# Six token tiles of the value projections move the 512 columns of a slot pair, with column sums re-timed

## The diff under test

The two weight buffers are placed as one tile of two parts. The slots `gv` and `v` keep two units each that move one slot's 256 columns (token tiles 0 and 1); the first slot of a pair has six more units (tiles 2 to 7) that move the 512 columns of both slots, with one eviction of 512 columns for `gv` and two of 256 for `v`. VectorE writes the low halves of both slots of a pair one after the other in the iteration of the slot before the pair's second. The column sums 4 and 5 come within slot 2 behind its fourth unit, 6 and 7 after slot 2, and those from 9 on one slot later than before. `tiles_at` is not changed.

```diff
+        self.paired = hi[1] - hi[0] == 8 and lo[1] - lo[0] == 8 and cw == CW
+        if self.paired:
+            self.pair = Halves(core, f"{tag}_w", hi[0], lo[0], [P, 2, KD, cw])
+            self.halves = [Part(self.pair, s) for s in range(2)]
...
+    def tokens_pair(self, nc, pe, bank, x, t, unit):
+
+        self.unit(nc, pe, bank.rearrange("p (s n) -> p s n", s=2), unit, [
+            (v[:, k, t * P:(t + 1) * P], w[:, :, k, :]) for w, v in passes(self.pair, x) for k in range(KD)])
...
-    groups = [("u", COL_U, 2, 4), ("gv", COL_GV, 2, TT), ("f", COL_F, 1, 2), ("v", COL_V, 2, TT), ("qk", 0, 4, 4)]
+    ALONE = 2
+    groups = [("u", COL_U, (4, 4)), ("gv", COL_GV, (TT, ALONE)), ("f", COL_F, (2,)), ("v", COL_V, (TT, ALONE)), ("qk", 0, (4, 4, 4, 4))]
...
+    def moves_pair(kind, c, j):
+
+        return kind in ("gv", "v") and c == 0 and j >= ALONE
+
...
     tiles_at = [[0], [1], [2, 3], [4, 5], [6, 7], [], [8], [9, 10], [11, 12], [13, 14], [15]]
...
-    sums_after = [[], [2, 3], *tiles_at[3:], []]
+    sums_after = [[], [2, 3], [6, 7], [], [], [8], [], *tiles_at[7:]]
+    sums_within = {(1, 1): (0, 1), (2, 3): (4, 5)}
...
             for n in range(len(slots)):
-                if n >= 2:
-                    ring.split_lo(nc.vector, dve, n % 2, n // 2, free_at(n))
-                if n == GV + 2:
-                    variances()
+                split_now = {GV - 1: (GV - 1, GV), GV: (), V - 1: (V - 1, V), V: ()}.get(n, (n,) if n >= 2 else ())
+                for k in split_now:
+                    if k == V:
+                        variances()
+                    ring.split_lo(nc.vector, dve, k % 2, k // 2, free_at(k))
...
                 for j in range(per):
                     at = first[n] + j
-                    if kind in ("gv", "v"):
+                    if moves_pair(kind, c, j):
+                        if j == ALONE:
+                            ring.ready(pe, (n + 1) % 2, (n + 1) // 2)
+                        ring.tokens_pair(nc, pe, core.bank[at % 4], h, j, at)
+                    elif kind in ("gv", "v"):
                         ring.tokens_unit(nc, pe, core.bank[at % 4], n % 2, h, j, at)
...
-                    if n == 1 and j == 1:
-                        column_sums(0)
-                        column_sums(1)
+                    for m in sums_within.get((n, j), ()):
+                        column_sums(m)
```

More of the change, by code:

```diff
@@ L150, in __init__ @@
         self.raw = [core.at(f"{tag}_raw{s}", raw[s], [P, KD, cw]) for s in range(2)]
-        self.halves = [Halves(core, f"{tag}_w{s}", hi[s], lo[s], [P, KD, cw]) for s in range(2)]
+        self.paired = hi[1] - hi[0] == 8 and lo[1] - lo[0] == 8 and cw == CW
+        if self.paired:
+            self.pair = Halves(core, f"{tag}_w", hi[0], lo[0], [P, 2, KD, cw])
+            self.halves = [Part(self.pair, s) for s in range(2)]
+        else:
+            self.halves = [Halves(core, f"{tag}_w{s}", hi[s], lo[s], [P, KD, cw]) for s in range(2)]
         self.loaded = core.sems(f"{tag}_loaded", 2, lasting)
@@ L706, in front @@
         core.sem(f"gm_{n}") for n in ("multiplied", "summed", "gates_ready", "gates_turned", "rows_ready"))
-    groups = [("u", COL_U, 2, 4), ("gv", COL_GV, 2, TT), ("f", COL_F, 1, 2), ("v", COL_V, 2, TT), ("qk", 0, 4, 4)]
-    slots = [(kind, col + CW * c, c, per) for kind, col, n, per in groups for c in range(n)]
+    ALONE = 2
+    groups = [("u", COL_U, (4, 4)), ("gv", COL_GV, (TT, ALONE)), ("f", COL_F, (2,)), ("v", COL_V, (TT, ALONE)), ("qk", 0, (4, 4, 4, 4))]
+    slots = [(kind, col + CW * c, c, per) for kind, col, pers in groups for c, per in enumerate(pers)]
     first = [sum(slot[3] for slot in slots[:n]) for n in range(len(slots) + 1)]
-    at_slot = {kind: [n for n, slot in enumerate(slots) if slot[0] == kind][-1] for kind, _, _, _ in groups}
+    at_slot = {kind: [n for n, slot in enumerate(slots) if slot[0] == kind][-1] for kind, _, _ in groups}
+    def moves_pair(kind, c, j):
+        return kind in ("gv", "v") and c == 0 and j >= ALONE
     GV, F, V, LAST = at_slot["gv"], at_slot["f"], at_slot["v"], len(slots) - 1
@@ L1482, in _ @@
                     bank = core.bank[at % 4]
-                    if kind == "gv":
+                    if moves_pair(kind, c, j):
+                        if kind == "gv":
+                            ins = nc.scalar.activation(gv[:, j, :], bank[:], ACT.Gelu_apprx_tanh)
+                        else:
+                            for part in range(2):
+                                heads = slice(4 * ((part + n) % 2), 4 * ((part + n) % 2) + 4)
+                                ins = nc.scalar.activation(v[:, heads, j, :], bank[:, part * CW:(part + 1) * CW].rearrange(
+                                    "p (a d) -> p a d", a=4), ACT.Copy)
+                    elif kind == "gv":
                         ins = nc.scalar.activation(gv[:, j, c * CW:(c + 1) * CW], bank[:, 0:CW], ACT.Gelu_apprx_tanh)
```

## What the kernel has to compute

```python
mod = jax.nn.silu(c) @ w_mod[l] + b_mod[l]                 # 6 x 1024 columns
sh1, sc1, g1, sh2, sc2, g2 = jnp.split(mod, 6, axis=-1)
h = modulate(rmsnorm(x, norm1_g[l]), sh1, sc1)
proj = h @ w_in[l]
q, k, v, f_logit, z, gate_a, gate_b = jnp.split(proj, SPLIT_POINTS, axis=-1)
log_f = jax.nn.log_sigmoid(f_logit + b_forget[l])
y_a = fox_attention(q, k, v, log_f)
y_b = gmlp_spatial_gating(jax.nn.gelu(z), ln_v_g[l], w_spatial[l], b_spatial[l])
...
x = x + g2[:, None, :] * peer(h2, w_query[l], sub_keys[l], expert_u[l], expert_v[l])
return rmsnorm(x, final_g)
```

## Baseline

| | before |
|---|---|
| time, median of 3 runs | 3000.59 us (2993.35 to 3004.34) |
| time of the profiled execution | 3002.01 us |
| its span | 3000.3 us |
| granted TensorE clock, mean | 0.985 of full speed |
| PE busy | 2868.0 us (96%) |
| PE weight load busy | 2549.3 us (85%) |
| DVE busy | 2439.9 us (81%) |
| ACT busy | 1120.1 us (37%) |
| POOL busy | 1231.7 us (41%) |

### Profiler output for the unedited kernel

One profiled execution on the slowest core, in us unless ns is written; L12 is line 12 of the kernel. 1 busy time (PEld: TensorE's weight loads), 2 busy tenths in 40 slices (PEclk: granted clock), 3 DMA queues, 4 the chain that ended last, 5 costly groups with the idle time before them and its releaser, 6 DMA issues.

```text
span 3000.3 us, 49349 instructions
## 1 busy us (share of the span) xinstructions
PE 2868.0 (96%) x16755; PEld 2549.3 (85%) x16755; DVE 2439.9 (81%) x4626; ACT 1120.1 (37%) x2221; POOL 1231.7 (41%) x977
## 2 busy tenths in 40 slices
PE   6999999999999989989999999999999999999995
PEld 4998888788788879978888889889889988888884
DVE  6455666675589989969999989989988989998997
ACT  6221445523356645533323333333332333332322
POOL 0001000010178810026666656655656556565561
PEclk9999999999999989999999999999999999999998
DMA  6436444243311028889999999989999999999995
GB/s 249 157 118 197 118 121 120 95 141 138 106 43 49 31 73 258 264 303 359 361 354 369 371 337 354 336 327 353 361 333 345 352 345 356 372 359 349 355 354 207
DMA packets 347113, 764.35 MB, mean 255 GB/s; under 512 B 21116, under 2 KB 176856, under 8 KB 341472
## 3 DMA queue, kind: packets, MB, share of 16 engines
q0 software_dynamic: 115712, 419.48, 37.1%
q1 hardware_dynamic: 223040, 338.93, 33.5%
q10 hardware_dynamic: 8224, 4.19, 0.5%
HBM read 688.49 MB, written 74.03 MB: 254 GB/s over the span
## 4 chain that ended last, share of the span: by engine, by line
PE 38%; DVE 7%; issue 6%; PEld 5%; DMA 4%; POOL 1%; DVEq 1%; ACT 0%; PEldq 0%; POOLq 0%; ACTq 0%
PE psum L2554 19%; PE psum L2547 19%; DMA ex_v_row<-in_expert_v,ex_row 3%; PEld psum L1728 3%; PEld psum L2239 2%; DVE ex_u_row L2788 2%; DVE acc L2797 2%; DMA ex_u_row<-in_expert_u,ex_row 1%; DVE h_lo L2779 1%; POOL ex_u_row L2504 1%; DVE ex_v_lo L2783 1%; POOL ex_v_row L2504 0%; DVEq L2863 0%; DVE acc L2854 0%; DVE fi_xs L3010 0%
## 5 line engine op out<-in xcount | busy, mean ns | idle before, releaser
L2504 POOL DMA_INDIRECT ex_u_row<-in_expert_u,ex_row x384 | 422.5, 1100 | 721.1 <-DVE ex_dot L2788 428.5
L2504 POOL DMA_INDIRECT ex_v_row<-in_expert_v,ex_row x384 | 537.9, 1401 | 152.8 <-issue 110.7
L2797 DVE SCALAR_TENSOR_TENSOR acc<-ex_v_row,ex_coef,acc 128x1024 f32<-128x1024 f32 x384 | 492.2, 1282 | 46.5 <-DMA ex_v_row<-in_expert_v,ex_row 46.0
L2788 DVE CUSTOM_DVE_ANT_0 ex_u_row<-ex_u_row,h_rows 128x1024 f32<-128x1024 f32 x384 | 466.1, 1214 | 16.2 <-DMA ex_u_row<-in_expert_u,ex_row 16.0
L2554 PE MATMUL psum<-ex_v_hi,ex_c_lo 128*128 128x512 f32 x1260 | 343.7, 395 | 25.0 <-DVE ex_v_lo L2783 24.9
L2554 PE MATMUL psum<-ex_v_lo,ex_c_hi 128*128 128x512 f32 x1260 | 339.8, 392 | 0.0
L2554 PE MATMUL psum<-ex_v_hi,ex_c_hi 128*128 128x512 f32 x1260 | 338.4, 391 | 0.0
L2547 PE MATMUL psum<-h_hi,h_lo 128*128 128x320 f32 x1712 | 288.7, 311 | 15.4 <-DVE acc L2854 10.5
L2554 PEld LDWEIGHTS psum<-ex_v_hi,ex_c_lo 128*128 128x128 f32 x1260 | 235.6, 189 | 74.6 <-issue 28.2
L2547 PE MATMUL psum<-h_lo,h_hi 128*128 128x320 f32 x1712 | 287.6, 310 | 0.0
L2547 PE MATMUL psum<-h_hi 128*128 128x320 f32 x1712 | 286.3, 309 | 0.0
(11 more groups left out here) (372 smaller groups left out, 5255.1 us busy)
## 6 DMA issues: line engine op xcount, KB each, us to landing
ex_vn<-in_expert_v SPq DMA_DIRECT2D x64, 1024.0 KB, 7.4
ex_un<-in_expert_u_t SPq DMA_DIRECT2D x43, 1024.0 KB, 8.4
ex_w<-w_dram SPq DMA_DIRECT2D x64, 640.0 KB
w_dram<-sc_w SPq DMA_DIRECT2D x9, 4096.0 KB, 15.0
gm_wm<-in_w_mod SPq DMA_DIRECT2D x14, 1024.0 KB, 5.4
pj_raw<-in_w_in SPq DMA_DIRECT2D x11, 1024.0 KB, 7.6
ex_un<-in_expert_u_t SPq DMA_DIRECT2D x21, 512.0 KB, 7.3
pr_wm<-in_w_mod SPq DMA_DIRECT2D x8, 1024.0 KB, 13.8
```

What stands on the lines that cost most here:

```text
L2504: nc.gpsimd.indirect_dma_start(to[:], None, all_rows, bass.IndirectOffsetOnAxis(row[s][:, col:col + 1], 0)).then_inc(done, 16)
L2788: nc.vector.tensor_tensor_reduce(out=u_row[k % 3][:], in0=u_row[k % 3][:], in1=h_rows[:, k % 3, :], scale=1.0, scalar=0.0, op0=ALU.mult, o ...
L2797: nc.vector.scalar_tensor_tensor(out=to, in0=v_row[k % 3][:], scalar=coef[:, k:k + 1], in1=to, op0=ALU.mult, op1=ALU.add).then_inc(row_use ...
```

## Measured

Change in run time: +0.94%.

| | before | after |
|---|---|---|
| time, median of 4 runs | 2999.68 us (2993.35 to 3004.34) | 3028.40 us (3027.29 to 3030.21) |
| time of the profiled execution | 3002.01 us | 3027.29 us |
| its span | 3000.3 us | 3025.6 us |
| granted TensorE clock, mean | 0.985 | 0.983 |
| PE busy | 2868.0 us (96%) | 2866.6 us (95%) |

The kernel became slower: ratio 1.0094, 95% interval 1.0081 to 1.0107. TensorE's busy time barely fell, although 288 matmuls fewer were issued; its idle time grew. The timeline of the kernel after shows where, around the ends of slots 1 and 2 (start and length in us, engine, line, operation, and in brackets the idle time before it with its releaser).

What follows compares the result with a forecast made beforehand. TensorE, never idle around the change and 96% busy over the span, was taken as the bound. Stalls, smaller waits and gain, 12.5 + 13 + 3 - 4 = 24 us as written, gave 3024 us, range 3012 to 3034.

Steps and rivals of the forecast that it cites:

- the order of the work: On VectorE: slot 3's split waits for slot 1's buffer, and tiles 2 and 3 follow it; the same again after slot 2.
- The two large terms: TensorE's stalls for column sums: about 12.5 us after slot 1 (sums 2, 3), about 13 us after slot 2 (6, 7).
- The small waits: Near 1 us before the value pairs, 1 us before the first query-key slot, 1 to 2 us at the end.
- The gain: Paired tiles on TensorE: 0.30 us saved each, about 4 us for 12, if two pieces stream as fast as one.
- the clock behind a wait: A lower clock after the two stalls: allowed for in the range, with no size given.
- The delay reached the end: TensorE is 96% busy over the span, so the delay was expected to reach the kernel's end.
- The other side: Later stages absorb the delay by prefetched transfers, leaving 4 us saved or nothing, 2998 us; chance of within 0.5%: 0.13.

## Review

### Why the prediction held, and which term was too small

The forecast was 3024 us, 0.8% slower, in a range of 3012 to 3034; the kernel took 3028.4 us, 0.94% slower than the 2999.7 us of before.

**The main cause is the order of the work, as forecast.** TensorE asks for column sums 2 and 3 right after the second `u` slot, and for 6 and 7 right after the first `gv` slot. VectorE multiplies the tiles for them only behind a weight split, and the split waits for that same slot to end, because it overwrites the buffer that the slot reads. The two places came about differently. At the first, VectorE's list changed: tiles that it had multiplied during the slot now follow the split. At the second, tiles 6 and 7 had stood behind that split before, too (split at 120.74 us, tiles at 122.95 and 127.13 us of the trace before); what changed is that TensorE asks for their sums one slot earlier (at 142.25 us before, after the second `gv` slot). Either way VectorE's row now runs between two slots, with TensorE idle but for the sums: from the last products of one slot to the first of the next it took 14.2 us at each place, where the trace before has 1.26 us at the first and 0.8 us at the second: 12.95 and 13.4 us more. With both waits taken away (tiles 2 and 3 multiplied ahead of the split again, sums 6 and 7 taken two slots later) and the pairs kept, the kernel took 2999.6 us, against 3001.9 us of the kernel before in the same set of runs; with one taken away, 3014.6 and 3012.3 us; with the new order and no pairs at all, 3030.5 us.

**The two large terms were right, to half a microsecond.** 12.5 and about 13 us were said, worked out by adding rows of the kernel before: the high split, the low split, and two tiles of 4.2 us each. The working was a little loose: its own rows give 107.3 - 94.4 = 12.9 us for the first, and the sum as written, 12.5 + 13 + 3 - 4, is 24.5 and not 24.

**The small waits were right in sum.** Some 3 us were said. The trace shows 0.7 us before the first value pair, 0.8 us before the first query-key slot and 0.8 us at the end, where sum 15 now stands behind the last slot (1.14 us from the last products to the next matmuls, less the 0.36 us that the sum itself took before): 2.3 us.

**The gain was right.** About 4 us were said for twelve paired tiles. A paired unit took 5.44 us, the same as a plain one of 512 columns, against 5.75 us for two units of 256, or 3.8 us over twelve. This is time within the units; the whole kernel showed no gain (see what stays open).

**The step that was too small: the clock behind a wait was left out of the sum,** and put only into the range. Behind the two places, where TensorE had waited 8.5 to 9.0 us and, after four one-column sums, 3.2 us more, the granted clock was 0.54 and 0.52 of full, most of the time the 1.2 GHz level. One unit of 24 matmuls took 4.32 us instead of 2.87, and two units took 8.52 us instead of 5.75: 1.4 + 2.8 = 4.2 us that the sum lacked. With it the sum is 12.95 + 13.4 + 2.3 + 4.2 - 3.8 = 29.1 us. Counted from the start of the second `u` slot, the first gate product starts 29.3 us later than before (327.86 - 71.63 = 256.23 us, 298.13 - 71.24 = 226.89 us). The split into 1.4 and 2.8 us belongs to this one execution: behind the same waits the slow clock cost 1.5 us at the second place with the first wait taken away, 2.8 us at the first with the second taken away, and 1.4 and 2.2 us with no pairs. The Trainium skill, "TensorE: Matmul & The Clock Gate", section "HAM oscillation — how this bites in real kernels", warns that a matmul engine kept waiting starts its next stretch at the lower clock; the granted clock of 0.54 and 0.52 behind the two waits, and of 1.00 where the waits had been taken away, agrees.

**The delay reached the end, as forecast.** The other side, that later stages take the delay up through prefetched transfers, did not show: against the 29.3 us, the medians differ by 28.7 us, 24 to 32 us by the interval. In the single profiled executions the spans differ by 25.3 us, but runs of the kernel before lie 11 us apart (2993.35 to 3004.34), so no later gain can be read from that pair.

What stays open: with both waits gone the pairs brought no measurable gain (ratio 0.9996, interval 0.9986 to 1.0006). Waits of 2.2, 0.8 and 0.6 us in that run's trace account for the 3.8 us by arithmetic; a kernel without them was not run. The new order without pairs took 2.1 us more than with them, but in another set of runs, and its own runs lie 7 us apart (3027.62 to 3034.79). Why the low clock lasted longer behind one wait than behind another is open.

### What to carry to other kernels

When an engine's list is reordered, or another engine asks for a result earlier, check every wait on that list: work that filled the time before a late buffer becomes work behind it, and an engine that was never idle waits for the whole row. Work out such a wait as the sum of the durations in the row, from the end of the reading unit to the signal, and add the slow clock behind it (1.4 to 2.8 us for each of the long waits here). A small gain in units (here 0.3 us for each of twelve) is worth looking at only after the waits for the second operand have been laid out as well.

### What the runs showed of the hardware

The moving operand read as two pieces of 256 columns that lie 8 KB apart in each partition streamed as fast as one piece of 512: 5.44 us for 24 matmuls in both forms. Behind the two long waits (8.54 and 8.98 us, each followed by four one-column sums and a second wait of 3.17 us) the granted clock was 0.54 and 0.52 of full, and the first eight matmuls of 256 columns took 1.85 us instead of 0.96. A short wait could go either way: behind 2.21 us the granted clock was 1.00 in the run with both waits taken away, and 0.52 (176.0 to 179.4 us) in the run with only the second taken away, where eight matmuls of 512 columns took 3.39 us instead of 1.81. The low clock lasted unequally long, and not by the place: the extra matmul time behind a long wait was 1.4, 1.4, 1.5, 2.2, 2.8 and 2.8 us in the six cases of four traces.
